# Paged latent attention: queries held in the array and latents streamed, with head sums by a selector matmul

**Profiler page.** How to read it: one execution, slowest core, us unless ns; L and a number is a source line. 1 busy time by engine, 2 the same in 40 slices (tenths; PEclk the granted TensorE clock), 3 DMA queues, 4 the chain that set the end, 5 groups by cost and what they waited for, 6 DMA issues and landing times.

```text
span 2007.7 us, 28123 instructions
## 1 busy us (share of the span) xinstructions
PE 1816.5 (90%) x11668; PEld 1559.5 (78%) x11668; DVE 977.9 (49%) x1747; ACT 598.0 (30%) x794; POOL 187.5 (9%) x336
## 2 busy tenths in 40 slices
PE   5899988998868988999989998989987689989998
PEld 3799987776645657999979998967766366689998
DVE  2443352585575634434453443446666665354443
ACT  2433231043221323333343332211422133244331
POOL 0000003500033000000000000062003120000000
PEclk8899999899677888999989999999976678889999
DMA  9465465422011562655435665463301127325442
GB/s 316 142 199 189 142 196 153 128 89 66 5 45 28 180 193 82 210 189 187 149 126 189 201 209 162 131 171 102 103 9 30 30 73 252 120 90 167 129 160 76
DMA packets 260312, 272.02 MB, mean 135 GB/s; under 512 B 10860, under 2 KB 255058, under 8 KB 260184
## 3 DMA queue, kind: packets, MB, share of 16 engines
q1 hardware_dynamic: 247308, 250.50, 39.0%
q0 software_dynamic: 12000, 19.63, 3.8%
q10 hardware_dynamic: 876, 0.09, 0.0%
HBM read 264.68 MB, written 5.50 MB: 135 GB/s over the span
## 4 chain that ended last, share of the span: by engine, by line
PE 82%; DVE 13%; ACT 2%; DMA 1%; issue 1%; SPq 1%; DVEq 0%; ACTq 0%
PE bank L791 16%; PE bank L793 15%; PE bank L792 15%; PE bank L892 9%; PE bank L1265 4%; PE bank L720 4%; PE bank L1017 3%; PE bank L1010 2%; PE bank L1169 2%; PE bank L738 1%; PE bank L751 1%; PE bank L1181 1%; PE bank L1036 1%; DVE big L1815 1%; DVE big L2125 1%
## 5 line engine op out<-in xcount | busy, mean ns | idle before, releaser
L793 PE MATMUL bank<-hT_r,ring_r 128*128 128x320 f32 x1408 | 438.8, 312 | 0.0
L793 PEld LDWEIGHTS bank<-hT_r,ring_r 128*128 128x128 f32 x1408 | 268.5, 191 | 0.0
L1572 DVE TENSOR_TENSOR ring_r<-ring,lat_pages_r 128x2048 fp32r<-128x2048 f32 (+1 forms) x68 | 151.4, 2229 | 172.8 <-ACT lat_pages_r L1296 172.8
L791 PE MATMUL bank<-hT_r,lat_pages_r 128*128 128x320 f32 x704 | 221.1, 314 | 13.8 <-DVE gates_r L1589 13.6
L792 PE MATMUL bank<-gates_r,lat_pages_r 128*128 128x320 f32 x704 | 219.1, 311 | 0.0
L793 PE MATMUL bank<-big_r,ring_r 128*128 128x320 f32 x704 | 218.8, 311 | 0.0
L892 PE MATMUL bank<-hT,ring 128*128 128x320 f32 x736 | 210.3, 446 | 8.4 <-DVE hT L1585 8.4
L892 PEld LDWEIGHTS bank<-hT,ring 128*128 128x128 f32 x736 | 143.3, 196 | 67.9 <-issue 13.2
L1296 ACT ACTIVATE lat_pages_r<-ring 128x2048 fp32r<-128x2048 f32 (+1 forms) x68 | 126.6, 1863 | 151.4 <-DMA ring<-in_w_ffn_out_dram 59.0
L791 PEld LDWEIGHTS bank<-hT_r,lat_pages_r 128*128 128x128 f32 x704 | 134.0, 190 | 22.1 <-issue 20.0
L792 PEld LDWEIGHTS bank<-gates_r,lat_pages_r 128*128 128x128 f32 x704 | 134.2, 191 | 0.0
(11 more groups left out here) (501 smaller groups left out, 3296.2 us busy)
## 6 DMA issues: line engine op xcount, KB each, us to landing
ring<-in_w_ffn_in_dram SPq DMA_DIRECT2D x88, 1024.0 KB, 5.8
ring<-in_w_ada_dram SPq DMA_DIRECT2D x40, 1024.0 KB, 6.2
sqk<-in_w_ada_dram SPq DMA_DIRECT2D x32, 1024.0 KB, 7.9
ring<-in_w_ffn_out_dram SPq DMA_DIRECT2D x32, 1024.0 KB, 5.5
ring<-in_w_in_dram SPq DMA_DIRECT2D x20, 1024.0 KB, 5.5
ring<-in_w_ffn_out_dram SPq DMA_DIRECT2D x16, 768.0 KB, 6.1
lat_pages<-in_cache_mla_latent_dram POOLq DMA_DIRECT2D x128, 64.0 KB, 2.1
ring<-in_w_out_dram SPq DMA_DIRECT2D x8, 1024.0 KB, 8.7
```

The source lines that it names most:

```text
L791: mm(out, w_h, x_h, start=start, stop=False)
L793: return mm(out, w_l, x_h, start=False, stop=stop)
L1572: go(v.tensor_tensor(slot_r(n, nk, 256), slot(n, nk, 256), w_hi_r[(w * FT + i) % HI][:, 0:nk].bitcast(F32), ALU.subtract), w_low)
```

**Starting point.**

| what | value |
|---|---|
| median of 3 executions | 2013.47 us (2010.5 to 2013.6) |
| the profiled execution | 2009.38 us, its span 2007.7 us |
| TensorE busy, matmul / weight load | 1816.5 us (90%) / 1559.5 us (78%) |
| VectorE busy | 977.9 us (49%) |
| ScalarE busy | 598.0 us (30%) |
| the chain that ended last, by engine | TensorE 82%, VectorE 13%, ScalarE 2%, DMA 1% |
| granted TensorE clock, mean | 0.909 of full speed |

**Reference program.**

```python
def mla_expand(latent, w_ukv, kn_nope):
    kv = (latent @ w_ukv).reshape(latent.shape[:-1] + (MLA_HEADS, MLA_NOPE + MLA_V))
    return rms_norm(kv[..., :MLA_NOPE], kn_nope), kv[..., MLA_NOPE:]

def mla_scores(q_nope, q_rope, k_nope, k_rope):
    s = jnp.einsum('bthd,bshd->bhts', q_nope, k_nope) + jnp.einsum('bthr,bsr->bhts', q_rope, k_rope)
    return s.astype(jnp.float32) * MLA_SCALE

def page_step(carry, phys):
    k_nope, v = mla_expand(cache_lat[layer, phys], w_ukv, kn_nope)
    s = mla_scores(q_nope, q_rope, k_nope, cache_kr[layer, phys])
    return online_update(carry, s, v), None
...
carry, _ = lax.scan(page_step, carry, page_table.T)
s = mla_scores(q_nope, q_rope, k_nope_new, k_rope_new)
s = jnp.where(jnp.tril(jnp.ones((T, T), dtype=bool)), s, -jnp.inf)
_, l, acc = online_update(carry, s, v_new)
o = acc / l[..., None]
```

**Modification.** The scores are turned round. For each sequence the 8 pages are 4 chunks of 256 keys (`KEYS`), and chunk k is worked on in columns 32k to 32k+31 of the array: the queries (32 columns) are the stationary operand and the transposed latents move. The result has a chunk and a row on the partitions and 256 keys on the free axis. The projection of the keys now has the weights stationary and latents moving (4 matmuls of 512 columns, before 8 of 256), and its squares are summed over a head and spread to that head's 8 rows by matmuls with the 0/1 matrix `headsel`. ScalarE takes the root of 128x256 elements (before 128x32) and VectorE their reciprocal. The probabilities are transposed (`soft_probs`) and copied by ScalarE (`soft_copy`) ahead of the value product, which also runs in four column groups; the denominators come from the exponential's `accum_out`. In the order of TensorE's program `turn(2)` and `turn(6)` come ahead of `value(0)` and `value(2)`, and `ada_pair(17)` ahead of `value(3)`. Some waits move with this: `att_mix` from `turn` to `score`, and the wait at the end of `value_taken` to the next use of bank 7. The new tokens' scores are transposed once, in 4 matmuls at the end of the prompt's attention. The diff without the layout of tiles, the semaphore counts and the places of the new calls in the other programs, its indentation cut:

```diff
...
         g, bb = divmod(b, GRP)
         if b:
-            pe.wait_ge(*due(att_mix, b))
             pe.wait_ge(*due(att_sq, 4 * b))
         pe.wait_ge(*due(pages_loaded[g % 2], 32 * GRP * NPG * (g // 2 + 1)))
         for i in range(NPG):
             pe.transpose(bank[4 + i // 4][:, (i % 4) * P:(i % 4 + 1) * P], lat_pages[:, g % 2, bb * NPG + i], c("ident"))
+        if b:
+            pe.wait_ge(*due(att_rk, b))
+        if b and bb == 0:
+            pe.wait_ge(*due(soft_act, 2 * g))
         for i in range(2):
             n = bb * NPG + 4 * i
             ins = pe.transpose(bank[6][:, 256 + i * P:256 + (i + 1) * P], kr_pages[:, g % 2, n:n + 4], c("ident"))
...
     def score(b):
-
         pe.wait_ge(*due(att_tc, b + 1))
-        for i in range(NPG):
-            mm(bank[7][:, i * 64:(i + 1) * 64], latT[:, i], qkT[:, b * 32:b * 32 + 64], start=True, stop=True)
+        for i in range(4):
+            half, pair = divmod(i, 2)
+            if i >= 2:
+                pe.wait_ge(*due(att_sq, 4 * b + i - 1))
+            mm(bank[4 + pair][:, :], wukv[:, 0, pair * P:(pair + 1) * P], latT[:, 4 * half:4 * half + 4],
+               start=True, stop=True).then_inc(att_k, 1)
+        if b:
+            pe.wait_ge(*due(att_mix, b))
+        if b and b % GRP == 0:
+            pe.wait_ge(*due(soft_dve, 5 * (b // GRP)))
+        for k in range(4):
+            mm(bank[7][32 * k:32 * k + 32, 0:KEYS], qkT[:, b], latT[:, 2 * k:2 * k + 2], start=True, stop=True)
         for i in range(2):
-            mm(bank[6][:, 256 + i * P:256 + (i + 1) * P], krT[:, i], qrep[:, b], start=True, stop=True)
-        for i in range(NPG):
-            n = 4 * b + i // 2
-            if i % 2 == 0 and n % 4 >= 2:
-                pe.wait_ge(*due(att_sq, n - 1))
-            ins = mm(bank[4 + n % 2][:, (i % 2) * 256:(i % 2) * 256 + 256], latT[:, i], wukv[:, 0],
-                     start=True, stop=True)
-            if i % 2:
-                ins.then_inc(att_k, 1)
+            for k in range(4):
+                n = 2 * k + i
+                ins = mm(bank[7][32 * k:32 * k + 32, KEYS + i * P:KEYS + (i + 1) * P], qrep[:, b, n % 4],
+                         krT[:, n // 4], start=True, stop=True)
+        ins.then_inc(att_scored, 1)
+        pe.wait_ge(*due(att_sq, 4 * b + 4))
+        for pair in range(2):
+            for k in range(4):
+                ins = mm(bank[6][32 * k:32 * k + 32, 0:KEYS], headsel[:, 16 - 16 * pair:48 - 16 * pair],
+                         sqk[:, 2 * (k // 2) + pair, KEYS * (k % 2):KEYS * (k % 2) + KEYS],
+                         start=pair == 0, stop=pair == 1)
+        ins.then_inc(att_sums, 1)
     def soft_turn(g):
         pe.wait_ge(*due(soft_dve, 5 * g + 1))
-        pe.transpose(bank[6][0:CW, 0:P], smax, c("ident")).then_inc(soft_pe, 1)
+        pe.transpose(bank[7][0:GRP, 0:P], smax, c("ident")).then_inc(soft_pe, 1)
     def soft_spread(g):
         pe.wait_ge(*due(soft_dve, 5 * g + 2))
-        mm(bank[6][:, P:P + CW], c("ones", CW), diag[0:CW], start=True, stop=True).then_inc(soft_pe, 1)
+        for k in range(4):
+            ins = mm(bank[7][32 * k:32 * k + 32, P:P + GRP], rmax[0:GRP], c("ident", GRP)[:, 0:GRP], start=True, stop=True)
+        ins.then_inc(soft_pe, 1)
+
+    def soft_probs(g):
+
+        pe.wait_ge(*due(soft_act, 2 * g + 1))
+        for i in range(2 * GRP):
+            pe.transpose(bank[7][:, i * P:(i + 1) * P], sall[:, i // 2, (i % 2) * P:(i % 2 + 1) * P], c("ident"))
+        for q in range(GRP):
+            ins = pe.transpose(bank[6][0:64, 64 * q:64 * q + 64], sall[0:64, q, KEYS:WIDE], c("ident", 64)[:, 0:64])
+        ins.then_inc(soft_pe, 1)
     def value(g):
-
-        pe.wait_ge(*due(soft_act, g + 1))
-        for i in range(NPG):
-            both = lat_pages[:, g % 2].rearrange("p (q i) n -> p i q n", q=GRP)[:, i]
-            mm(bank[6][0:CW, 0:GRP * P], sall[:, i], both, start=i == 0, stop=False)
-        mm(bank[6][0:CW, 0:GRP * P], sall[0:64, NPG], lat_tok[0:64, 2].unsqueeze(1).to_broadcast([64, GRP, P]),
-           start=False, stop=True)
-        for i in range(NPG + 1):
-            ins = mm(bank[6][0:CW, 256:260], sall[:, i], c("ones")[:, 0:4], start=i == 0, stop=i == NPG)
-        ins.then_inc(group_used, 1)
+        pe.wait_ge(*due(soft_act, 2 * g + 2))
+        for q in range(GRP):
+            for i in range(2):
+                for k in range(4):
+                    mm(bank[7][32 * k:32 * k + 32, q * P:(q + 1) * P], prob[:, 2 * q + i, 32 * k:32 * k + 32],
+                       lat_pages[:, g % 2, q * NPG + 2 * k + i], start=i == 0, stop=i == 1 and k != q)
+            mm(bank[7][32 * q:32 * q + 32, q * P:(q + 1) * P], probn[0:64, q, 32 * q:32 * q + 32], lat_tok[0:64, 2], start=False, stop=True)
+        mm(bank[7][:, 256:256 + GRP], c("rep32"), dsum, start=True, stop=True).then_inc(group_used, 1)
     def value_taken(g):
         pe.wait_ge(*due(soft_dve, 5 * g + 4))
-        pe.transpose(bank[6][:, 0:CW], prow[0:CW], c("ident", CW)[:, 0:CW]).then_inc(soft_pe, 1)
-        pe.wait_ge(*due(soft_dve, 5 * g + 5))
+        for q in range(GRP):
+            ins = mm(bank[7][:, 264 + 32 * q:296 + 32 * q], prow[:, q], c("rep32")[:, 0:32], start=True, stop=True)
+        ins.then_inc(soft_pe, 1)
     pe.wait_ge(*due(ssd_dve, 1))
...
         for j in range(2):
             ins = mm(bank[2 * r + j][:, 0:T], wlru[:, r, j], cv[:, 6 + j], start=True, stop=True)
     ins.then_inc(lru_pe, 1)
+    soft_probs(0)
+    turn(2)
     value(0)
     value_taken(0)
-    turn(2)
     score(2)
     pe.wait_ge(*due(lru_act, 3))
     pe.wait_ge(*due(lru_dve, 2))
...
             soft_turn(1)
         if d == 5:
             soft_spread(1)
+        if d == 7:
+            soft_probs(1)
     def block_sums(cc, j, banks):
...
     soft_spread(2)
     out_norm(0)
     ada_pair(10)
+    soft_probs(2)
+    turn(6)
     value(2)
+    out_norm(1)
     value_taken(2)
-    turn(6)
-    out_norm(1)
     ada_pair(11)
     score(6)
     ada_pair(12)
...
     ada_pair(15)
     soft_spread(3)
     ada_pair(16)
+    soft_probs(3)
+    ada_pair(17)
     value(3)
     value_taken(3)
+    pe.wait_ge(*due(soft_dve, 20))
     for h in range(4):
         r = slice(64 * (h % 2), 64 * (h % 2) + 64)
         ins = mm(bank[7][r, (h // 2) * 64:(h // 2) * 64 + 64], wukv[:, 1, h * 64:(h + 1) * 64],
                  pn.rearrange("p b (h t) -> p b h t", h=4)[:, :, h], start=True, stop=True)
     ins.then_inc(mla_pe, 1)
-    ada_pair(17)
     out_norm(4)
     ada_turn(l, 17, ada_rows_mix[:, 1], 1, 2 * ADA_FFN)
...
     def att_squares(b):
         if b:
-            ac.wait_ge(*due(att_in, b))
+            ac.wait_ge(*due(att_sums, b))
         for i in range(4):
             n = 4 * b + i
             ac.wait_ge(*due(att_k, n + 1))
             o.go(f(sqk[:, i], bank[4 + n % 2][:, :], ACT.Square), att_sq)
     def att_root(b):
-        ac.wait_ge(*due(att_in, b + 1))
-        o.go(f(rk[:, b % 2], rk[:, b % 2], ACT.Sqrt), att_rk)
+        if b >= 2:
+            ac.wait_ge(*due(att_mix, b - 1))
+        ac.wait_ge(*due(att_sums, b + 1))
+        o.go(f(rk[:, b % 2], bank[6][:, 0:KEYS], ACT.Sqrt, bias=eps, scale=1.0 / 64), att_rk)
     def soft_exp(g):
         ac.wait_ge(*due(soft_dve, 5 * g + 3))
-        o.go(f(sall, sall, ACT.Exp, scale=SCALE), soft_act)
+        for q in range(GRP):
+            o.go(f(sall[:, q], sall[:, q], ACT.Exp, bias=nmax[:, q:q + 1], scale=SCALE, accum_out=dsum[:, q:q + 1]),
+                 soft_act if q == GRP - 1 else None)
+
+    def soft_copy(g):
+        ac.wait_ge(*due(soft_pe, 4 * g + 3))
+        o.go(f(prob, bank[7][:, :].rearrange("p (a n) -> p a n", a=2 * GRP), ACT.Copy))
+        o.go(f(probn[0:64], bank[6][0:64, 0:128].rearrange("p (a n) -> p a n", a=GRP), ACT.Copy), soft_act)
     ac.wait_ge(*due(ssd_pe, 1))
...
+        do(v.memset(headsel[:, :], 0.0))
+        go(v.tensor_copy(headsel[:, 16:32].rearrange("p (h n) -> p h n", h=2), bview(c("rows64"), 8)))
...
     def att_inv(b):
-        for i in range(4):
-            ve.wait_ge(*due(att_sq, 4 * b + i + 1))
-            go(v.tensor_reduce(ssk[:, b % 2, 8 * i:8 * i + 8], sqk[:, i].rearrange("p (a n) -> p a n", a=8), AX.X, ALU.add))
+        ve.wait_ge(*due(att_rk, b + 1))
+        go(v.reciprocal(rk[:, b % 2], rk[:, b % 2]))
+
+    def att_scores(b):
         o.settle()
-        do(v.tensor_scalar(rk[:, b % 2], ssk[:, b % 2], 1.0 / 64, EPS, MUL, ADD))
-        go(v.reciprocal(rk[:, b % 2], rk[:, b % 2]), att_in)
-
-    def att_scores(b):
-        ve.wait_ge(*due(att_rk, b + 1))
-        dst = sall[:, 0:NPG, (b % GRP) * 32:(b % GRP) * 32 + 32]
-        do(v.tensor_tensor(dst.rearrange("p a (h t) -> p a h t", h=4),
-                           bank[7][:, :].rearrange("p (a h t) -> p a h t", a=NPG, h=8)[:, :, 0:4],
-                           bview(rk[:, b % 2].rearrange("p (a h) -> p a h", h=4), TS), MUL))
-        do(v.tensor_tensor(dst, dst, bank[6][:, 256:512].rearrange("p (a n) -> p a n", a=NPG), ADD), att_mix)
```

(79 more changed lines are left out.)

**Outcome.** The kernel now needs 1.0% less time.

The changed kernel took 1992.16 us (median of 4 runs, 1987.06 to 1994.64) against 2012.7 us before: a ratio of 0.9895, 95% interval 0.988 to 0.991, 20.5 us faster. A second measurement of the same kernel, beside some of the experiments, gave 0.9907 (0.989 to 0.9923). The profiled execution took 1994.64 us, the slowest of the four, and the profiled one of the kernel before 2009.38 us, so the two traces show 14.7 us of the gain.

The account below looks back on a forecast made before the run. The prediction took the two mixers' chain of waits between TensorE and VectorE, mostly on TensorE, as the bound. TensorE's 8 us plus VectorE's 2.5 per layer, twice, is 21 us off 2013.5: 1992 us, between 1974 and 2016.

Parts of the forecast that it names:

- Durations of the single products: TensorE in the mixers: 4 score matmuls about 0.5 us, 8 rotary 0.5 to 0.9, 8 for sums 0.9; VectorE's reciprocal about 1.75.
- The scores' share: TensorE's scores, projection and sums in each mixer: a sequence goes from about 5.9 to 5.5 us, 3 us per layer.
- The value product: TensorE's value product per group: transposes and matmuls gain about 2.4 us, the dropped wait and filled gaps about 0.5.
- the cut to 8: TensorE's gain of near 11 us per layer counted as 8, because some is hidden behind VectorE.
- VectorE, a gain of 2 to 3 us per layer net: Mixers: VectorE loses about 1.5 us of work per sequence; some 4 us per layer gained where it is late, net 2 to 3.
- The prediction's second half: Mixers, last square to score: sums, a wider root and the 1.75 us reciprocal make this way about 1.2 us longer.
- The path to the slower side: Sums, root and reciprocal in line, TensorE waiting for squares: 3 us lost at each of 16 sequences, about 2040 us; slower 0.15.

**Why the prediction was right in its time and wrong in its parts.**

The prediction was 1992 us, the measured median 1992.16, 20.5 us below before. The main cause is TensorE's score products, in their form and their order. Turned round, with the queries (32 columns) stationary in four column groups, scores and rotary part take 1.0 us per sequence instead of 2.2 at full clock and 4.6 at half clock; and with the key projection in front of them they run at full clock in the six sequences ahead of the output norm, and cover the time that ScalarE needs for the last square. The whole gain lies in the part of each mixer ahead of that norm: it took 183.2 us in both layers before and 175.6 and 171.2 in the changed kernel. TensorE's matmuls for scores, projection and sums in these sequences fell from 44.9 to 39.1 us and from 44.2 to 36.8, 13.2 of the 19.6 us (10.8 of 19.6 in a second trace of the changed kernel). With scores and projection put back in their old form, everything else changed, the kernel took 2022.8 us (ratio 1.0066 to the kernel before, where the changed kernel has 0.9907), and this part was 10.7 and 12.6 us longer; with only their order put back it took 2017.9 us (1.0054). Either loses the whole gain and more. The remaining 6 to 9 us ahead of the norm are not assigned: two value products stand there too, and some moved transposes and waits that no run put back.

**Durations of the single products: right.** The modulation matmuls, 16 in 1.86 us, gave the price of four column groups: 0.5 us for the scores (measured 0.57), 0.5 to 0.9 for the rotary part (0.44), 0.9 for the sums (0.91). The reciprocal, drawn between widths of 128 and 512, was to take 1.75 us and took 1.753. The Trainium skill's "TensorEngine Tiling (Array Packing)", When to Use Tiling, names this move, a swap of stationary and streaming operand with fourfold column tiling where the streaming side has 32 columns. The trace agrees: the projection streamed 2048 columns in 3.62 us with the whole array held, the modulation's 16 matmuls of 32 stationary columns 4096 in 1.86 us, 3.9 times as fast.

**The scores' share, 0.4 us saved per sequence and 3 us per layer: too small.** It was worked out at full clock, from the cheapest of the old score rows, 1.73 us in sequence 3. In sequence 1 TensorE stood at half clock (0.50) through the old scores, 3.60 us of them, and in sequence 2 again 3.67. There the products with their sums fell from 9.9 to 7.6 us and from 8.8 to 8.0 in layer 0, and in layer 1 from 9.8 to 7.1 and from 10.2 to 7.1 (in a second trace to 8.3, 8.4, 7.0 and 8.7). In sequence 3 of layer 0, at full clock before, nothing was saved: 5.9 us before, 6.1 after. Put back alone, the old form costs 33.6 us in the two mixers, against the 19 us that 1.2 us in 16 sequences make at full clock. TensorE's half-clock time in the mixers fell from some 255 to some 207 us with the change, but that time alone does not order the kernels: with the old products in the old order it was some 202 us, and that kernel took 2022.3 us. The Trainium skill's "TensorE: Matmul & The Clock Gate", Part 1, says that the array is throttled by default and activity releases it. The trace agrees as far as that the clock stood at 0.50 after waits and rose while the projection streamed. It does not agree with the kernel that issues its value products twice, where matmuls filled 17.5 of 18 us and the clock stayed at 0.50.

**The value product, 2.4 us per group plus filled gaps, counted as most of 8 us per layer: right as a saving of work, wrong as to where it would show.** A group's value product took 5.3 us before and about 3.0 with its new transposes at full clock. The forecast's own sum does not come out: 3 us for the scores and 2.4 for each of four groups are 12.6 us and not "near 11", before the cut to 8 that no row gives; and the 0.6 us of the new tokens' part, 0.57 in the trace, is not among the rows that it names. From the output norm to the output projection, where two groups stand, the kernel before took 70.0 and 72.8 us and the changed one 72.7 and 72.7; the repeat of it 69.7 and 72.0. TensorE's matmul time did fall there, by 4.8 and 9.5 us, but its idle time rose by 7.5 and 9.5. Most of that is a wait that the kernel before does not have: 3.3 and 4.6 us in the middle of the projections of sequences 6 and 7, for ScalarE's squares, which stand behind roots that wait for VectorE's reciprocals of 4.17 us for the output norm. Four matmuls put into each of these waits changed nothing, 1992.5 against 1989.5 us with overlapping intervals, so TensorE is not the limit there. In layer 1 a load also stands on the chain of waits of the changed kernel:
```profile
1680.95 7.69 DMA ring<-in_w_ada_dram
```
The repeat has it too (7.48 us), and so have both layers of the kernel with the short reciprocal, 72.0 us in that stretch in each; the kernel before has none. TensorE waited 0.3 to 1.6 us for it. No run takes the wait for the squares or the load away, so how the saving divides between them stays open. The run with the value products issued twice took 2022.4 us, 32 us more, and nearly all of it in this stretch; but 3.6 us of added work per layer brought 41.4 us at half clock with it, more than the kernel before has there (19.6 and 29.1), so it does not price what the change saved.

**VectorE, a gain of 2 to 3 us per layer net: wrong in sign or nil.** The step was that VectorE's reductions are late on the chain. The 684 ns reductions gave way to a reciprocal of 1753 ns, 8 us less work per layer, but VectorE now waits 39 us per layer for the root. With the reciprocal cut to its old width the kernel took 1979.0 us, 10 us less; with the four reductions back as well, 1985.8 us, against 1989.5 for the changed kernel measured beside them; the intervals overlap. The prediction's second half, that the longer way from square to score gives something back, is what the 10 us show.

**The path to the slower side** (TensorE waits for the squares at a lower clock, 3 us lost at each of 16 sequences) came about only in part. Ahead of the output norm the small matmuls hid the wait for the squares; in sequences 6 and 7 TensorE waits 3.3 and 4.6 us for them. With the scores in front it waits a further 0.7 us per sequence for the last square, and that kernel is slower than before.

The forecast time was thus met by luck, by terms that missed in opposite directions: scores too small, value product behind the output norm and VectorE too large.

**What to carry to other kernels.**

Where one side of a product has only 32 columns, hold that side in the array, stream the long one in four column groups, and put a long dense product in front of the small ones and ahead of whoever must read it: with form and order together the kernel is 1% faster than before, with either one alone it is 0.5 to 0.7% slower. A likely reason is that the added sums (0.9 us per sequence) and the long reciprocal are then not paid for. Price TensorE's work at the clock that the trace grants at that very place, not at the same line's best row; and when a reduction is traded for a wide reciprocal, look at the way to the next consumer, not at busy time. Ask of saved work what the engine waits for next: behind the output norm TensorE's saving became waiting.

**What the runs showed beyond that.**

- A small addition can cost four times its length: 3.6 us of value products per layer made one stretch 14.3 to 16.6 us longer, with 18 us at a clock of 0.50 in a row where the kernel without them was at 1.00.
- The granted clock of one stretch varies between executions of one kernel. In the changed kernel the first part of layer 0's mixer, with the SSD group's cumulative sums and the scores of sequence 0, had 17.0 us at half clock in one execution and 7.2 in another, and took 30.3 and 27.8 us; the kernel's times range over 7.6 us (1987.06 to 1994.64).
- 13.7 us of extra matmuls per execution (four times 3.43 us) cost nothing measurable where they filled a wait: 1992.5 against 1989.5 us, ratios 0.9905 and 0.9907.
